# Two adaLN modulation items of a hybrid trunk handed over by output columns instead of by contraction quarters

**Profile.** How to read it: one execution, slowest core, us unless ns; L and a number is a source line. 1 busy time by engine, 2 the same in 40 slices (tenths; PEclk the granted TensorE clock), 3 DMA queues, 4 the chain that set the end, 5 groups by cost and what they waited for, 6 DMA issues and landing times.

```text
span 1553.3 us, 25832 instructions
## 1 busy us (share of the span) xinstructions
PE 1381.2 (89%) x9273; PEld 920.9 (59%) x9273; DVE 726.1 (47%) x1526; ACT 434.3 (28%) x1017; POOL 406.1 (26%) x609
## 2 busy tenths in 40 slices
PE   4999998999999895999988599999999959999882
PEld 2877777677887554555544377677774445555440
DVE  3655555455655347632222424555555476422224
ACT  3334334244334210000000545555443110000002
POOL 3232022020223001343422333344430023434320
PEclk8899999999999996999989689999999969999996
DMA  8253553543015326999999503211117269999994
GB/s 357 91 214 130 200 200 127 196 166 119 10 55 216 96 91 242 415 423 422 420 422 418 215 21 117 82 68 68 68 68 311 82 241 372 419 422 422 423 401 193
DMA packets 56695, 350.32 MB, mean 226 GB/s; under 512 B 18408, under 2 KB 18880, under 8 KB 30992
## 3 DMA queue, kind: packets, MB, share of 16 engines
q1 hardware_dynamic: 44992, 332.02, 53.9%
q0 software_dynamic: 11520, 16.83, 3.0%
q10 hardware_dynamic: 80, 0.04, 0.0%
HBM read 342.45 MB, written 27.34 MB: 238 GB/s over the span
## 4 chain that ended last, share of the span: by engine, by line
PE 69%; DMA 18%; DVE 7%; ACT 3%; issue 2%; SPq 0%; ACTq 0%; POOL 0%; DVEq 0%; POOLq 0%
PE PS L989 8%; PE PS L746 7%; DMA hT<-in_moe_w_down_dram 7%; PE PS L748 7%; PE PS L747 7%; PE PS L937 6%; DMA Dr<-in_moe_w_down_dram 5%; DMA Dr<-in_ada_w_dram 4%; PE PS L996 4%; PE PS L829 3%; PE PS L848 3%; PE PS L717 3%; PE PS L845 2%; PE PS L1016 2%; PE PS L1006 2%
## 5 line engine op out<-in xcount | busy, mean ns | idle before, releaser
L746 PE MATMUL PS<-hHi,Whi 128*128 128x512 f32 x512 | 226.9, 443 | 3.7 <-issue 3.7
L1226 ACT COPY arena<-PS 128x512 f32<-128x512 f32 (+3 forms) x256 | 112.4, 458 | 332.2 <-PE PS L829 178.6
L748 PE MATMUL PS<-hHi,Wlo 128*128 128x512 f32 x512 | 202.5, 395 | 0.0
L747 PE MATMUL PS<-hLo,Whi 128*128 128x512 f32 x512 | 201.4, 393 | 0.0
L989 PE MATMUL PS<-Wr,arena 128*64 128x256 f32 x1408 | 167.1, 392 | 5.0 <-DVE arena L1998 4.8
L2207 POOL TENSOR_TENSOR Wlo<-Wr,Whi 128x512 fp32r<-128x512 f32 (+1 forms) x80 | 104.7, 1325 | 197.6 <-ACT Whi L1226 197.0
L989 PEld LDWEIGHTS PS<-Wr,arena 128*64 128x64 f32 x1408 | 102.5, 142 | 84.6 <-issue 31.5
L1432 ACT ACTIVATE arena<-PS 128x128 f32<-128x128 f32 x72 | 20.0, 277 | 472.2 <-PE PS L989 393.0
L2262 POOL DMA_INDIRECT y_rows<-arena x72 | 74.8, 1039 | 253.5 <-DVE arena L2010 240.8
L746 PEld LDWEIGHTS PS<-hHi,Whi 128*128 128x128 f32 x512 | 97.5, 190 | 35.3 <-issue 21.6
L748 PEld LDWEIGHTS PS<-hHi,Wlo 128*128 128x128 f32 x512 | 96.7, 189 | 21.9
(11 more groups left out here) (357 smaller groups left out, 2421.4 us busy)
## 6 DMA issues: line engine op xcount, KB each, us to landing
Wr<-in_moe_w_gate_up_dram SPq DMA_DIRECT2D x52, 2048.0 KB, 18.7
Dr<-in_ada_w_dram SPq DMA_DIRECT2D x42, 1024.0 KB, 26.7
Dr<-in_moe_w_down_dram SPq DMA_DIRECT2D x28, 1024.0 KB, 22.5
arena<-in_moe_w_gate_up_dram SPq DMA_DIRECT2D x14, 2048.0 KB
hT<-in_moe_w_down_dram SPq DMA_DIRECT2D x26, 1024.0 KB
Wr<-in_gdn_w_dram SPq DMA_DIRECT2D x8, 2048.0 KB, 8.6
Wr<-in_fox_w_dram SPq DMA_DIRECT2D x8, 2048.0 KB, 7.7
shift_scale<-in_moe_w_down_dram SPq DMA_DIRECT2D x12, 1024.0 KB
```

The source lines that it names most:

```text
L746: mm(out_ap, a_hi, b_hi, start=(k == 0), stop=False)
L747: mm(out_ap, a_hi, b_lo, start=False, stop=False)
L748: return mm(out_ap, a_lo, b_hi, start=False, stop=(k == KD - 1))
L1226: return nc.scalar.copy(dst, src)
```

**Starting point.**

- time, median of 3 runs: 1561.91 us (1560.99 to 1564.63)
- the profiled execution's own time: 1555.12 us
- its span: 1553.3 us
- busy: PE, PEld: 1381.2 us (89%), 920.9 us (59%)
- busy: DVE, ACT, POOL: 726.1 us, 434.3 us, 406.1 us
- chain that ended last, by engine: PE 69%, DMA 18%, DVE 7%, ACT 3%
- granted TensorE clock, mean: 0.941
- PE busy, 0 to 50 us: 27.2 us of 50

**Computes.**

```python
c_act = jax.nn.silu(c)
for i in range(DEPTH):
    ada = (c_act @ ada_w[i] + ada_b[i])[:, None, :]
    sh1, sc1, g1, sh2, sc2, g2 = jnp.split(ada, 6, axis=-1)
    h = rms_norm(x) * (1.0 + sc1) + sh1
    ...
        y = gdn_mixer(h, gdn_w_in[j], ...)   # proj = h @ w_in: q, k, v, gate, and a, b (decay, write strength)
```

**Change tried.**

- The two items are laid out by output: each pair of pieces (`c` = 0 to 3) holds 256 output columns of both items with the whole contraction, in the place, size and order of the transfers before. The four products side by side are now four parts of the contraction, and a product with `group_heads` (ones at rows 0, 32, 64, 96) adds them while it makes columns.
- For each pair two blocks k are handed over: product, two copies, four thin products, one add of the bias (now part of `rows_in`), two passes over `hT`, then their a and b products, the last two blocks' after the first two steps of the projection.
- All eight blocks of x are normalised and transposed between the first pair's product and its hand-over; `hLo` is made between the pairs, and the triangle masks are spread over the pairs.
- `busy` takes its operand from `ones`, and 2 products of constants are put ahead of the first pair, 4 after the second and 1 after the third, into a bank that nobody reads.

```diff
@@ -182,6 +182,7 @@
         negtri = sb("negtri", [P, P])
         rows_in = sb("rows_in", [P, P])
         cols = sb("cols", [P, P])
+        first_bias = cols[:, 107:107 + 2 * KD].rearrange("p (i k) -> p i k", i=2)
...
@@ -438,11 +440,8 @@
             load(rows_in[:], rows, small_in)
             load(X[:], x.rearrange("a (n p) d -> p (a n) d", p=P), x_in)
             load(abW[:], gdn_ab, small_in)
-            sp.wait_ge(consts, 1)
-            for item in range(2):
-                bias_load(item, small_in)
             for a in range(ADA_FIRST):
-                load(first_item(a), ada_w[a // 4, a % 4], ada_first[a // 2])
+                load(first_item(a), ada_w[a % 2, a // 2], ada_first[a // 2])
                 if a == 3:
                     section_loads(gdn_w, 0, 0, mix_w[0])
             load(nega[:], gdn_a_log[0].partition_broadcast(P), small2_in)
...
@@ -465,14 +464,12 @@
                 for r in parts:
                     a = d * ADA_PER_HEAD + r
                     if a < 2:
-                        sp.wait_ge(ada_ps, ADA_FIRST)
+                        sp.wait_ge(ada_ps, 3 * 3 + 2)
                     else:
                         sp.wait_ge(ada_part, a - 1)
                     item = 2 + a // 4
                     if r % 4 == 0:
-                        if item < 4:
-                            sp.wait_ge(first_rows_ok, 2)
-                        else:
+                        if item >= 4:
                             sp.wait_ge(ada_rowok, item - 3)
                         bias_load(item, ada_in[0])
...
@@ -674,10 +671,10 @@
             def tile(ap, n):
                 return ap[:, n * P:n * P + P]
 
-            def busy(products):
+            def busy(products, bank=7):
 
                 for _ in range(products):
-                    mm(PS[7][:], ident[:], negmask[:, 0:4, :].rearrange("p l j -> p (l j)"), start=True, stop=True)
+                    mm(PS[bank][:], ident[:], ones[:].unsqueeze(1).to_broadcast([P, 4, P]), start=True, stop=True)
...
@@ -719,27 +716,48 @@
                                   start=(q == 0 and kk == 0), stop=(q == 3 and kk == 1))
                 return last
 
-            pe.wait_ge(act_setup, 1)
-            for a in range(ADA_FIRST):
-                if a % 2 == 0:
-                    pe.wait_ge(ada_first[a // 2], 32)
-                quarters((PS[7], PS[0])[a // 4], first_item(a), a % 4).then_inc(ada_ps, 1)
-                if a in (1, 3):
-                    norm_transposes(0, a - 1)
-                    norm_transposes(0, a)
-
-            pe.wait_ge(first_rows_ok, 2)
-            for i in range(2):
-                for kk in range(2):
-                    at = (2 * i + kk) * 4
-                    last = mm(PS[1][:, at:at + 4], ada_acc[:, i, kk * P:kk * P + P], ident[:, 0:P:32], start=True, stop=True)
-            last.then_inc(ada_ps, 1)
-            for k in range(KD):
+            def first_quarter(c):
+
+                pe.wait_ge(ada_first[c], 32)
+                for item in range(2):
+                    for r in range(2):
+                        for j in range(4):
+                            k = 4 * r + j
+                            last = mm((PS[7], PS[0])[item][32 * j:32 * j + 32, ADA_W * (c % 2):ADA_W * (c % 2) + ADA_W],
+                                      cact[:, k:k + 1].to_broadcast([P, 32]), first_item(2 * c + item)[:, k * ADA_W:k * ADA_W + ADA_W],
+                                      start=(r == 0), stop=(r == 1))
+                    last.then_inc(ada_ps, 1)
+
+            def first_columns(c):
+
+                pe.wait_ge(first_rows_ok, c + 1)
+                for item in range(2):
+                    for kk in range(2):
+                        at = item * KD + 2 * c + kk
+                        last = mm(PS[1][:, at:at + 1], ada_acc[:, item, kk * P:kk * P + P], group_heads[:], start=True, stop=True)
+                last.then_inc(ada_ps, 1)
+
+            def write_and_decay(k):
+
                 pe.wait_ge(h_mod, k + 1)
                 for n in range(NT):
                     last = mm(PS[6][:, n * 2 * H:(n + 1) * 2 * H], tile(hT[:, k, :], n), abW[:, k, :],
                               start=(k == 0 and n == 0), stop=(k == KD - 1 and n == NT - 1))
                 last.then_inc(ab_ps, 1)
+
+            busy(2, 5)
+            pe.wait_ge(act_setup, 1)
+            pe.wait_ge(cols_ok, 3)
+            for c in range(4):
+                first_quarter(c)
+                if c == 0:
+                    for n in range(NT):
+                        norm_transposes(0, n)
+                first_columns(c)
+                if c > 0:
+                    write_and_decay(2 * c - 2)
+                    write_and_decay(2 * c - 1)
+                busy((0, 4, 1, 0)[c], 5)
...
@@ -767,7 +785,10 @@
                     if k == KD - 1:
                         last.then_inc(proj_ps, 1)
 
-            project(0, 0, 0, KD)
+            project(0, 0, 0, 2)
+            write_and_decay(6)
+            write_and_decay(7)
+            project(0, 0, 2, KD)
...
@@ -1569,18 +1590,24 @@
             dve.wait_ge(cols_ps, 1)
             cpv(cols[:], PS[0][:, 0:P]).then_inc(cols_ok, 1)
 
-            dve.wait_ge(consts, 4)
-            xi = hT[:, 0, 0:P].bitcast(I32)
-            xj = hT[:, 0, P:2 * P].bitcast(I32)
-            xl = hT[:, 1, 0:P].bitcast(I32)
-            xf = hT[:, 2, 0:P]
-            link(TT(xi, xi, xj, ALU.bitwise_xor))
-            TS(negtri[:], upto[:], -1.0, -NEG, ALU.add, ALU.mult)
-            for l in range(LEVELS):
-                link(TS(xl, xi, l, None, ALU.logical_shift_right))
-                link(TS(xf, xl, 1.0, -1.0, ALU.is_equal, ALU.mult))
-                link(TT(negmask[:, l, :], xf, before[:], ALU.mult))
+            dve.wait_ge(consts, 3)
+            nc.vector.tensor_reduce(group_heads[:], ident[:, 0:P:32], AX_X, ALU.add)
             dve.wait_ge(cols_ok, 2)
+            TS(first_bias[:, 1, :], first_bias[:, 1, :], 1.0, None, ALU.add).then_inc(cols_ok, 1)
+
+            xi, xj, xl = Pp[:, 0:P].bitcast(I32), Pp[:, P:2 * P].bitcast(I32), XiT[:, 0:P].bitcast(I32)
+            xf = XiT[:, P:2 * P]
+
+            def triangle_masks(levels):
+
+                if 0 in levels:
+                    dve.wait_ge(consts, 4)
+                    link(TT(xi, xi, xj, ALU.bitwise_xor))
+                    TS(negtri[:], upto[:], -1.0, -NEG, ALU.add, ALU.mult)
+                for l in levels:
+                    link(TS(xl, xi, l, None, ALU.logical_shift_right))
+                    link(TS(xf, xl, 1.0, -1.0, ALU.is_equal, ALU.mult))
+                    link(TT(negmask[:, l, :], xf, before[:], ALU.mult))
...
@@ -1618,28 +1645,36 @@
                     take_tile(0, n - 1)
             take_tile(0, NT - 1)
 
-            for i in range(2):
-                dve.wait_ge(ada_ps, 4 * (i + 1))
-                TT(ada_acc[:, i, :], (PS[7], PS[0])[i][:, 0:ADA_W], ada_bias[:, i, :], ALU.add).then_inc(first_rows_ok, 1)
-            dve.wait_ge(ada_ps, ADA_FIRST + 1)
-            of_k = lambda ap: ap.rearrange("p (j kk) -> p kk j", kk=2)
-            made = PS[1][:, 0:2 * KD].rearrange("p (i kk j) -> p i kk j", i=2, kk=2)
-            cpv(of_k(modc[:, 0, :]), made[:, 0])
-            link(TS(of_k(modc[:, 1, :]), made[:, 1], 1.0, None, ALU.add))
+            def h_part(phase, k):
+
+                dve.wait_ge(h_hi, phase // 2 * KD + k + 1)
+                dve.wait_ge(ab_ps, phase // 2 * KD + k + 1)
+                TT(hLo[:, k, :], hT[:, k, :], hHi[:, k, :], ALU.subtract).then_inc(h_lo, 1)
+
+            made = PS[1][:, 0:2 * KD].rearrange("p (i k) -> p i k", i=2)
             dve.wait_ge(n_ta, NT)
-            for k in range(KD):
-                TS(hT[:, k, :], hT[:, k, :], modc[:, 1, k:k + 1], modc[:, 0, k:k + 1], ALU.mult, ALU.add).then_inc(h_mod, 1)
+            for c in range(4):
+                dve.wait_ge(ada_ps, 3 * c + 2)
+                cpv(ada_acc[:, 0, :], PS[7][:, ADA_W * (c % 2):ADA_W * (c % 2) + ADA_W])
+                cpv(ada_acc[:, 1, :], PS[0][:, ADA_W * (c % 2):ADA_W * (c % 2) + ADA_W]).then_inc(first_rows_ok, 1)
+                dve.wait_ge(ada_ps, 3 * c + 3)
+                of_c = slice(2 * c, 2 * c + 2)
+                link(TT(modc[:, :, of_c], made[:, :, of_c], first_bias[:, :, of_c], ALU.add))
+                for k in (2 * c, 2 * c + 1):
+                    TS(hT[:, k, :], hT[:, k, :], modc[:, 1, k:k + 1], modc[:, 0, k:k + 1], ALU.mult, ALU.add).then_inc(h_mod, 1)
+                if c > 0:
+                    h_part(0, 2 * c - 2)
+                    h_part(0, 2 * c - 1)
+                triangle_masks((range(0, 2), range(2, 6), range(6, 7), ())[c])
+            h_part(0, 6)
+            h_part(0, 7)
...
@@ -2397,10 +2432,12 @@
     rows[0:CONV * 24] = a["gdn_conv"].reshape(CONV * 24, P)
     rows[96:104] = a["c"].reshape(KD, P)
     rows[104] = a["gdn_norm"][0]
+    rows[107:107 + 2 * KD] = a["ada_b"].reshape(12, KD, P)[0:2].reshape(2 * KD, P)
```

(19 more changed lines are left out.)

**Predicted.** It took serial work after the last weights (35.4 us) to bound the start; the projection starting 7.5 us earlier, near 46.5, plus 1 us in its first products was summed to 8 us: 1554 us, 1549.5 to 1559.5 in 8 of 10 cases.

**Effect.** The kernel now needs 0.9% more time.

The change made the kernel slower. It took 1574.8 us (median of 4 runs, 1571.18 to 1576.15) against 1561.45 us for the kernel before (4 runs, 1559.44 to 1564.63): a ratio of 1.009, 95% interval 1.0059 to 1.0121. The profiled execution has a span of 1569.2 us against 1553.3, that is 15.9 us more.

The account below looks back on a forecast made before the run.

Parts of the forecast that it names:

- The last weights still land at about 35.4 us and the rest is serial: Before the projection: last pair still lands at about 35.4 us, serial work follows; gains there reach the end nearly whole.
- The filling products and the earlier a and b products close the idle gap: TensorE's idle 26.1 to 30.4 us is closed; last pair's product near 1.9 us instead of 3.6, projection saves 1 us.
- VectorE falls behind and takes the third pair near 35 us: Between pairs: VectorE's low parts wait for ScalarE, four masks of 0.85 us each follow; third pair taken near 35 us.
- After the last pair, half the work remains: After the last pair: two blocks' hand-over and four blocks' a and b products remain, 6.2 us at the pace before.
- The way to the other side: Before and into the projection: low clock stays, fillers delay pairs, low parts stall first steps; near 1563 us; slower: 0.04.

**Why the prediction was wrong.**

The forecast was 1554 us, 7 to 8 us faster, with 0.04 for slower; the kernel took 1574.8 us, 13 us more than before.

**The main cause.** The hand-overs were to run under the transfers. Instead they became a row of steps that wait for each other, late and at the low clock, and the projection started 10 us later. The mark below is ScalarE's copy of the first head's second product, at 67.02 us before and 82.60 after. Two pieces of work were put into the series of hand-overs, and each cost more there than the forecast allowed. (1) VectorE's first passes over `hT` and the first masks fell into GpSimd's 10.3 us pass for the weights' low parts. They took 9.8 us (26.97 to 36.81) where they take 3.1 us with GpSimd out of the way, so TensorE stood idle for 7.9 us. With GpSimd's pass put off and nothing else changed, the second pair was copied 6.75 us earlier, the mark came 6.7 us earlier and the time was 1569.3 us instead of 1574.8 (9.1 us over the kernel before instead of 13.3). (2) The clock had fallen at about 27.3 us, 2.5 us before TensorE fell idle, and stayed at 0.50 until about 47.3; the products meant to keep it up lasted 6.0 us for the first four. They brought the full clock back, from 47.3 to 54.6 us, and cost more than it was worth. Leaving out the products after the pairs, with the masks already at the start, moved the mark 6.5 us earlier and the time from 1568.7 to 1562.5 us. The 15.6 us at the mark divide, along one path through the runs, into masks to the start 4.7 us, products of constants out 6.5, and the 4.3 us that still lay between that kernel and the one before. This is a division and no test, as the steps of any path sum to the whole, and each is read from one profiled execution; the 4.7 us hold 1.7 us the other way, as the first pair's product was slower in that execution (3.6 us instead of 1.9) with the same work ahead of it. In time only both parts together are clear of noise: with both taken out the ratio to before is 1.0019 (0.9988 to 1.0049), against 1.009 (1.0059 to 1.0121) for the change; the intervals of the kernels between them overlap their neighbours'.

Point by point:

- *The last weights still land at about 35.4 us and the rest is serial; what is moved ahead of the projection reaches the end.* In the two executions compared this held, with the other sign: 15.6 us at the mark, 15.9 at the end of the span. So close an agreement is partly luck, since the part behind the mark differed by 10 us between the eight profiled executions, and the medians differ by 13.3. With products of constants in TensorE's idle gaps, the masks first and none behind the hand-overs, 2.8 us of lead at the mark left nothing at the end.
- *The filling products and the earlier a and b products close the idle gap, so mostly full clock.* This step failed, and it carried most of the sum: 1.7 us in the last pair's product, 2.5 in 32 thin products and 1 in the projection, of 8. The gap was not closed but moved and grew, from 4.3 us (26.1 to 30.4) to 7.9 us (29.8 to 37.6): the products stood behind the very hand-over that was late. Nor would closing it have been enough. With GpSimd's pass put off TensorE waited only 1.3 us at that place, and the clock was still at 0.50 from 28 to 41 us. In the kernel before the trace had a warning too: the clock fell again at about 43 us in an unbroken row of thin products, and stayed at 0.50 with TensorE all busy. I took busy for enough. With products of constants in the gaps and after the thin products of each of the first six blocks, the clock did hold from 39 us.
- *VectorE falls behind and takes the third pair near 35 us.* It took the third pair at 50.9, and for another reason: VectorE had been waiting 3.9 us for that pair's product, which stood behind 3.4 us of a and b products and 6.0 of products of constants on TensorE. Where VectorE did fall behind was one pair earlier, at 36.8, by steps that the sum doesn't name: the first two passes and the masks between the first and the second pair. The forecast priced only the four masks after the second pair, at 0.85 us each, which is what a mask costs with GpSimd idle. The kernel before shows the other price, in its second pass of the same kind (timeline, VectorE and GpSimd):

```profile
64.18 2.33 DVE L1678 SCALAR_TENSOR_TENSOR arena<-arena,taps 128x512 f32<-128x512 f32 x3
67.72 0.49 DVE L1676 TENSOR_SCALAR arena<-arena,taps 128x512 f32<-128x512 f32 x1 [1.21 <-ACT arena L1226]
68.24 5.22 DVE L1678 SCALAR_TENSOR_TENSOR arena<-arena,taps 128x512 f32<-128x512 f32 x3
73.39 1.51 DVE L1676 TENSOR_SCALAR arena<-arena,taps 128x512 f32<-128x512 f32 x1
```

```profile
27.37 9.85 POOL L2207 TENSOR_TENSOR Wlo<-Wr,Whi 128x512 fp32r<-128x512 f32 x8 [22.35 <-ACT Whi L1226]
...
68.21 12.91 POOL L2207 TENSOR_TENSOR Wlo<-Wr,Whi 128x512 fp32r<-128x512 f32 x8 [4.65 <-ACT Whi L1226]
```

  Line 1676 takes 0.49 us ahead of GpSimd's pass and 1.51 within it, three steps of line 1678 take 2.33 us and then 5.22. The first pass, 27.37 to 37.22, lay where the change put the first passes and masks; VectorE had been all but idle there. The Trainium skill says, in "SBUF — State Buffer", section "SBUF: two separate sides", that VectorE and GpSimd share a port pair that is "an exclusive lock, not a bandwidth split", taken for a whole instruction by a GpSimd instruction, or by a VectorE instruction in a two-port mode or with two SBUF inputs. The trace agrees: steps of 0.23 us became 1.2 us, about one instruction of GpSimd each (1.28), and copies out of PSUM kept their 0.42 us. Which mode the steps with one input ran in, no trace here shows.
- *After the last pair, half the work remains.* True of the amount, but no pair waited for its transfer any more. With the masks at the start and no products of constants after the pairs, a pair costs TensorE 9.75 us in series at the low clock, and pairs land 5.0 us apart. With the products that hold the clock, a pair costs 7.9 (37.72 to 45.62, the first 1 us of it still at the low clock). An estimate from the rows at full clock without such products is 5.6 us (product 1.93, copies 0.8, columns 1.05, a and b products 1.8), still over 5.0.
- *The way to the other side: the low clock stays and the fillers delay each pair, ending near 1563 us.* The first half is what happened. The second is not: from the projection's first product TensorE ran without a gap. The price was 12 us short; the forecast gives no terms for it, and the runs show 6.7 us at the mark for VectorE beside GpSimd alone. The chance of 0.04 was far too low for a sum that hung on the clock.

How much of the loss the clock is by itself can't be split off: no run changes it without changing TensorE's work. Nor is it shown why the kernel with only the products of constants left out took 1576.3 us although its profiled execution is 4.7 us ahead of the change at the mark; the three executions without a trace show a mean clock of 0.929 to 0.934, the profiled one 0.938.

**What to carry to other kernels.**

Before work moves into another engine's waiting time, look at who else is active there: VectorE steps that read and write SBUF, laid under a GpSimd pass, went at GpSimd's pace here (1.17 to 1.35 us instead of 0.23 to 0.29), and the price stood in a stretch of the old trace where both already worked. Work handed over in pieces hides under the transfers only if one piece's round trip over all engines is shorter than the distance between arrivals; add that trip up at the clock which the stretch really has. Products that were to hold the clock cost 6.5 us at the mark behind the hand-overs, more than the full clock they brought back was worth; between the transposes and while VectorE copied they brought the mark 7.2 us forward. That this shortens the whole kernel is not shown: it measured 1559.1 us against 1557.9 before.

**What the runs showed of the hardware.**

- **VectorE beside GpSimd.** A pass over 128x512 in SBUF took 0.54 us alone and 1.42 us during GpSimd's subtractions, a 128x128 step 0.23 and 1.2. The price varies: two passes in a row took 1.00 us alone, 2.75 in the change and 1.96 with the masks first. GpSimd's subtractions came 1.23 us apart with VectorE nearly idle (kernel before, from 27.4 us) and 1.61 apart beside VectorE's steps (from 68.2 us). Copies out of PSUM did not slow down (0.42 us at 31.00, within the pass, with the masks first and no products after the pairs).
- **The clock against kinds of work.** In the kernel before it fell at about 43 us in a full row of 16-column products. The projection's 512-column products then ran at the low clock from 54.0 to 56.7 us; with the masks first and no products after the pairs they did from 56.5 to 59.4. In the change the low clock lasted from 64.0 to 75.2, but not all of this is dense work: 16-column products stand in it from 66.6 to 69.8, and from their end it took 5.2 us of 512-column products until the rise. The clock had last fallen at about 43, 29 and 61.5 us in these three. A late fall by itself doesn't explain the long stretch: with products of constants in the idle gaps the clock fell at about 49.2, as the projection began, and was full again at about 52.6, within a row of 16-column products. "TensorE: Matmul & The Clock Gate" of the Trainium skill, Part 1, says that "the default state is throttled, and activity releases the throttle"; the rise under 512-column products agrees, and no run here shows what sets the 11 us.
- **The first pair's product** took 1.93 us in two of the kernels (the change, GpSimd's pass later) and 3.6 us in the other five changed ones, with the same 3.6 us of products of constants ahead of it. A single trace's speed there says little.
